# The moving rows of a split-precision projection kernel, moved by 64 bytes in SBUF

## The edit

The first row of `xsplit` starts 16 elements (64 bytes) later. `xsplit` grows by as much, so every tile that lies behind it, `latents` among them, moves by 64 bytes too. Tiles ahead of `xsplit` (the weights, the constants, `attnT`, `ksh` and the ones) stay. Modulo 256, reads of 304 columns move from 12 to 76, reads of 288 columns from 76 to 140, and the 288 and 432 columns of `latents` from 76 to 140.

```diff
 X_ROW = 320
 CK_ROW = 448
-ROW_GAP = 19
+ROW_GAP = 35
 REST_GAP = 0
```

## What the kernel has to compute

```python
h = rmsnorm(x)
p = h @ w_in                      # one projection: MLA latents, mLSTM q, k, v, gates
attn = mla(p)                     # rmsnorm(cq) @ w_q_up, ckv @ w_kv_up, 16 heads
ml_h = mlstm(p)                   # 4 heads, chunkwise recurrence
y = x + concat([attn * silu(z_A), ml_h * silu(z_B)]) @ w_out
```

## Baseline

| | before |
|---|---|
| time, median of 3 | 2017.95 us (2017.24 to 2018.38) |
| profiled execution | 2017.73 us, span 2015.9 us |
| TensorE matmul busy | 2004.2 us, 99% of the span, 14891 matmuls |
| TensorE weight load busy | 1975.3 us, 98% |
| VectorE busy | 1192.9 us, 59% |
| ScalarE busy | 909.6 us, 45% |
| GpSimd busy | 177.9 us, 9% |
| granted clock of TensorE | 1.00 |
| chain that ended last | TensorE 97%, ScalarE 1% |
| DMA | 323.27 MB, 160 GB/s over the span |

### One profiled run, no edit

One profiled execution on the slowest core, in us unless ns is written; L12 is line 12 of the kernel. 1 busy time (PEld: TensorE's weight loads), 2 busy tenths in 40 slices (PEclk: granted clock), 3 DMA queues, 4 the chain that ended last, 5 costly groups with the idle time before them and its releaser, 6 DMA issues.

```text
span 2015.9 us, 36197 instructions
## 1 busy us (share of the span) xinstructions
PE 2004.2 (99%) x14891; PEld 1975.3 (98%) x14891; DVE 1192.9 (59%) x2273; ACT 909.6 (45%) x1813; POOL 177.9 (9%) x202
## 2 busy tenths in 40 slices
PE   9999999999999999999999999999999999999998
PEld 8999999999999999999999999999999999999998
DVE  5545677767567676665765555444455665554554
ACT  5644455555444344344444444444444553333333
POOL 0001033433300000000000000000000000000000
PEclk9999999999999999999999999999999999999999
DMA  9665533433365454554545655565556556666665
GB/s 255 185 174 150 123 119 98 116 88 124 108 173 153 136 172 128 176 146 142 172 136 170 172 170 169 168 168 169 171 170 171 168 179 191 191 193 193 194 194 140
DMA packets 213821, 323.27 MB, mean 160 GB/s; under 512 B 25104, under 2 KB 89128, under 8 KB 213656
## 3 DMA queue, kind: packets, MB, share of 16 engines
q1 hardware_dynamic: 210408, 317.42, 54.7%
q10 hardware_dynamic: 3248, 3.54, 0.5%
HBM read 310.11 MB, written 9.62 MB: 159 GB/s over the span
## 4 chain that ended last, share of the span: by engine, by line
PE 97%; ACT 1%; DVE 0%; DMA 0%; SPq 0%; issue 0%; ACTq 0%; DVEq 0%
PE bank L1742 30%; PE bank L1746 30%; PE bank L1745 30%; PE bank L2013 1%; PE bank L1978 1%; PE bank L1915 1%; PE bank L1912 1%; PE bank L1914 1%; PE bank L1979 1%; DMA xt<-in_x_prompt_dram 0%; ACT rsb L839 0%; PE bank L2086 0%; PE bank L1767 0%; ACT rsb L837 0%; PE bank L2112 0%; ACT whi L747 0%
## 5 line engine op out<-in xcount | busy, mean ns | idle before, releaser
L1144 DVE TENSOR_TENSOR wlo<-raw,whi 128x512 fp32r<-128x512 f32 (+1 forms) x1256 | 818.2, 662 | 758.6 <-ACT whi L747 753.7
L1742 PE MATMUL bank<-xsplit,whi 128*128 128x288 f32 (+2 forms) x4128 | 1219.4, 295 | 0.3 <-DVE wlo L1144 0.3
L1746 PE MATMUL bank<-xsplit,wlo 128*128 128x288 f32 (+2 forms) x4128 | 1211.6, 294 | 0.0
L1745 PE MATMUL bank<-xsplit,whi 128*128 128x288 f32 (+2 forms) x4128 | 1211.4, 293 | 0.0
L747 ACT CAST whi<-raw 128x512 fp32r<-128x512 f32 (+1 forms) x1256 | 707.0, 575 | 961.9 <-PE bank L1746 918.9
L1742 PEld LDWEIGHTS bank<-xsplit,whi 128*128 128x128 f32 (+1 forms) x4128 | 772.8, 187 | 3.0 <-issue 1.1
L1745 PEld LDWEIGHTS bank<-xsplit,whi 128*128 128x128 f32 (+1 forms) x4128 | 772.8, 187 | 1.9 <-issue 1.0
L1746 PEld LDWEIGHTS bank<-xsplit,wlo 128*128 128x128 f32 (+1 forms) x4128 | 772.2, 187 | 0.0
L1742 PE MATMUL bank<-latents,whi 128*128 128x288 f32 (+1 forms) x352 | 113.4, 322 | 1.9 <-ACT vt L885 1.0
L1745 PE MATMUL bank<-latents,whi 128*128 128x288 f32 (+1 forms) x352 | 106.9, 304 | 0.0
L1746 PE MATMUL bank<-latents,wlo 128*128 128x288 f32 (+1 forms) x352 | 106.8, 303 | 0.0
(11 more groups left out here) (300 smaller groups left out, 1214.9 us busy)
## 6 DMA issues: line engine op xcount, KB each, us to landing
raw<-in_w_in_dram SPq DMA_DIRECT2D x313, 512.0 KB, 3.8
raw<-in_w_out_dram SPq DMA_DIRECT2D x128, 512.0 KB, 3.9
raw<-in_w_in_dram SPq DMA_DIRECT2D x146, 256.0 KB, 3.1
raw<-in_w_q_up_dram SPq DMA_DIRECT2D x48, 384.0 KB, 3.3
raw<-in_w_kv_up_dram SPq DMA_DIRECT2D x16, 512.0 KB, 3.6
xres<-in_x_prompt_dram SPq DMA_DIRECT2D x32, 128.0 KB, 3.8
out_dram<-ytok SPq DMA_DIRECT2D x28, 128.0 KB, 3.4
xt<-in_x_prompt_dram SPq DMA_DIRECT2D x7, 384.0 KB, 8.7
```

The costliest lines, as they stand in the source:

```text
L1144: ins = tt(lo, src, hi.bitcast(f32), ALU.subtract)
L1742: ins = mm(out, w_hi, m_hi, start=start, stop=False, **kw)
L1745: mm(out, w_hi, m_lo, start=False, stop=False, **kw)
L1746: return mm(out, w_lo, m_hi, start=False, stop=stop, **kw)
```

## Forecast, written ahead of the run

TensorE was taken as the bound, its time the sum of start-to-start distances. 2017.95 less 7.8 us for 304 columns, nothing for 288, gave 2010; it predicted 2011 us, range 1998 to 2040.

## On the chip

The edit cost 0.54% of the run time.

| | before | after |
|---|---|---|
| time, median | 2018.1 us | 2028.82 us (2028.77 to 2028.92) |
| ratio to before | | 1.0054, 95% interval 1.0042 to 1.0066 |
| profiled span | 2015.9 us | 2027.0 us |
| TensorE matmul busy | 2004.2 us | 2015.5 us |
| TensorE weight load busy | 1975.3 us | 1987.1 us |

The kernel became 0.54% slower. The instruction counts are the same, and so are the bytes moved. TensorE is busy 11.3 us longer, and no other engine changed by more than 1.3 us.

The account below looks back on a forecast made before the run.

Parts of the forecast that it names:

- What bounds the kernel: Whole kernel where the change acts: TensorE bounds it, busy 2004.2 of 2015.9 us, at full clock in every slice.
- For 288 columns the rows show no price for position; 140 costs the same as 76: Matmuls of 288 columns: sums over `ksh` at 64 and 192 take 291 ns, as at 76, so no added cost.
- The 304 columns pay 2.8 ns for being read at 12 and lose that at 76: 2,784 matmuls of 304 columns: 302 ns against 299.2 by slope, put down to position 12; gain of 7.8 us.
- the 7.2 that the prediction allowed for 16 more: Matmuls of 304 columns: 7.2 ns added to the 130 ns of 288 columns, making 137.2 ns.
- the 18 starts: 18 matmuls of 304 columns in 2.51 us, 139.4 ns each, said to show the same excess as the durations.
- the 7.8 us forecast: Matmuls of 304 columns moved to 76: 2,784 times 2.8 ns saved, 7.8 us.
- The rival, "288 columns leave a good place at 76": 10,464 matmuls of 288 columns lose 2.8 ns each at 140, 29.3 us, about 2039 us; slower by over 0.2%: chance 0.30.
- The other tiles and the other engines: Outside TensorE: sizes and order unchanged, ScalarE and VectorE 45% and 59% busy and off the chain; no term given.

## Looking back

### Why the prediction was wrong

**What bounds the kernel: right.** TensorE is busy for 2015.5 of 2027.0 us after the change, at granted clock 1.00 (its 2.4 GHz level), and the whole difference is in its start-to-start distances.

**"For 288 columns the rows show no price for position; 140 costs the same as 76": this step failed, and it decided the outcome.** The main cause of the slowdown is that matmuls of 288 columns went from 130.0 to 131.1 ns apart, 9,600 x 1.1 = 10.6 us of the 10.7 us (10.1 us when added up start by start). With the activation rows alone moved by 64 bytes and all else in place the kernel took 2029.31 us against 2017.66. The cost does not belong to the address, though. With the split weights moved by the same 64 bytes as the rows, the rows read at 140 again cost 130.0 ns and the kernel took 2017.56 us. With the weights moved and the rows left at 76 it was 133.3 ns and 2042.03 us, and the rows moved by 64 bytes the opposite way against unmoved weights gave 133.3 ns and 2041.46 us. What counts first is the distance in SBUF from the stationary weights to the moving rows. All matmuls of one width share it modulo 256 bytes, as the rows are 1280 bytes apart and the weight blocks 512. The four distances tried, in nanoseconds from start to start in unbroken stretches:

| rows minus weights, modulo 256 | 288 columns | 304 columns |
|---|---|---|
| 204 | 130.0 ns (before) | 140 ns (after the change) |
| 12 | 131.1 ns (after the change) | 138.3 ns |
| 76 | 130.0 or 133.3 ns in one and the same kernel | 137.3 ns |
| 140 | 133.3 ns | 140 ns (before) |

The row of 76 is the limit of this account: with the rows moved by 128 bytes from their place before, some stretches ran at 130.0 and some at 133.3 ns, eight executions took about 2019 us and two about 2028. The distance was the same in all of them, and what chooses between the two paces was not found.

The comparison on which the step stood was a false one. It took the duration of a sum over squared rows, which lie at 64 and 192, as a witness that those places are as cheap as 76. But that matmul has other weights (a tile of ones at 192), so its distances are others, and its duration depends on its neighbours: with none of its operands moved it went from 291 to 298 ns when the activation rows moved.

**"The 304 columns pay 2.8 ns for being read at 12 and lose that at 76": failed.** The excess does hang on placement, since 304 columns fell from 140 to 137.3 ns when only the weights moved and the rows stayed at 12. That is the 130 ns of 288 columns plus the 7.2 that the prediction allowed for 16 more, so there the excess is gone. But the change took the 304 columns from distance 140 to distance 204, where they cost 140 ns as well. The size rested on durations: the 18 starts that the prediction set beside them as saying the same gave 139.4 less 137.2, that is 2.2 ns and not 2.8. None of the 7.8 us forecast arrived. Moving 64 bytes from a dear place was taken to mean moving to a cheap one, on the strength of another width that was cheap there.

**The rival, "288 columns leave a good place at 76": right in direction.** Its term was mis-sized, and so was its time of 2039 us, which also counted the gain of the 304 columns. It charged 10,464 matmuls of 288 columns 2.8 ns each, the price of the 304 columns. For the 9,600 out of the activations the price was 1.1 ns. The 864 out of the latents lost 0.5 us in all by their starts, which the time does not show (with all tiles behind the activations moved alone the kernel took 2017.48 us against 2017.66).

**The other tiles and the other engines: rightly left out of the sum.** Moving the tiles behind the activations alone made no difference to the time (ratio 0.9999, 0.9990 to 1.0009). The place of the weights was left out too, and that was the mistake named above. The writes of weights by VectorE and ScalarE have no part in the loss: after the last of them the starts of 288 columns are 130.0 ns apart before the change and 131.2 ns after it.

The Trainium skill, page "SBUF — State Buffer", section "Who interferes with whom", gives TensorE two independent read ports, one for the moving operand and one for weight loads, and says that only the port pair of VectorE and GpSimd contends. By that rule the two reads would not disturb each other and the time would have stayed at 2018 us. The time did not stay there: it was 2028.82 us, and 2017.56 us with weights and rows moved together against 2042.03 us with the weights moved alone. That it is these two reads that disturb each other is concluded by elimination, but the times cannot be had from the rule as it stands, and the measurement decides.

The page "TensorE: Matmul & The Clock Gate" of the Trainium skill, section "Back-to-back issue gap", says that the spacing in a stream of weight loads and matmuls is set by both together. The runs agree as far as they go: with only the weights moved the spacing of matmuls over unmoved rows changed, from 130.0 to 133.3 ns.

### What to carry to other kernels

Where TensorE is the bound and every matmul loads fresh weights, the place of the moving rows relative to the weights is a thing to check by itself: here it cost up to 24 us of 2018, with no instruction changed, and none of the places tried was clearly faster than the one before. Vary the distance and not the address, look at each width of the moving operand, and after any edit that resizes a tile between the two check the time from start to start again. Time such a kernel several times, since one placement here gave 2019 us in most executions and 2028 in two of ten. When a duration in the trace is used as the price of a placement, compare only matmuls with the same neighbours and the same weights, and take the time from start to start in a long unbroken stretch.

### What was not expected of the hardware

- The spacing of TensorE's matmuls depends on the relative place in SBUF of its two operands: 130.0, 131.1 and 133.3 ns for 288 columns at distances 204, 12 and 140 modulo 256. The effect is there without any write to the weights.
- The best distance depends on the width of the moving operand: 204 is the best of the four for 288 columns (130.0 ns in every stretch) and, with 140, the worst for 304 (140 ns).
- At distance 76 the 288 columns have two paces, 130.0 and 133.3 ns, each steady until other matmuls or a wait break the stream. What chooses between them was not found. A step finer than 64 bytes was not tried.
